# S5 outputs from four products and negated output matrices, in place of two summed states

### What does this kernel compute?

```python
def s5_mix(u, a_re, a_im, b_re, b_im, c_re, c_im, d, log_step, w_glu, b_glu):
    ...
    bu_re = jnp.einsum('blgc,gnc->blgn', uf, bbar_re)
    bu_im = jnp.einsum('blgc,gnc->blgn', uf, bbar_im)
    ...
    _, _, s_re, s_im = lax.associative_scan(_complex_affine_combine, elems, axis=1)
    y = (jnp.einsum('blgn,gcn->blgc', s_re, c_re.astype(F32))
         - jnp.einsum('blgn,gcn->blgc', s_im, c_im.astype(F32))
         + d.astype(F32) * uf)
    y = jax.nn.gelu(y.reshape(B, L, MIX_W))
    y = y * jax.nn.sigmoid(y @ w_glu.astype(F32) + b_glu.astype(F32))
    return y.astype(u.dtype)
```

### What does the change do?

The sums of the products are left out. The outputs' matmuls take the four products themselves, two to a real part and two to an imaginary part. One of the four enters with a minus, so the real parts of the two output matrices are held a second time, negated (`NEG`), made once ahead of the loop. The products get a second buffer in place of the states' two, and VectorE's wait for the outputs of two steps ago moves ahead of the products.

```diff
-    S = k.sb("s5_states", [P, 2, 2, LC], s)
+    QQ = [Q, k.sb("s5_products", [P, 2, 2, LC], s)]
+    NEG = k.sb("s5_c_negated", [P, 2, ST * 32], s)
...
             t(scl[:, 1], scl[:, 1], X[:, 0], ALU.subtract).then_inc(e.sem, e.tick())
+            v.tensor_scalar(NEG[:, 0], sc[:, 0], -1.0, None, ALU.mult).then_inc(e.sem, e.tick())
+            v.wait_ge(e.sem, e.now())
+            v.tensor_scalar(NEG[:, 1], scl[:, 0], -1.0, None, ALU.mult).then_inc(e.sem, e.tick())
             v.wait_ge(e.sem, e.now())
             v.sem_inc(ready.sem, 1)
...
-                for c in range(2):
-                    pe.matmul(k.PS[m % 2][r, 0:LC], SC[:, c, i, :], S[:, i % 2, c, :], start=(c == 0), stop=(c == 1),
+                q, w = QQ[i % 2], slice(32 * i, 32 * i + 32)
+                for n, (c, x, a) in enumerate(((SC[:, 0, i, :], 0, 1), (NEG[:, 0, w], 1, 0), (SC[:, 1, i, :], 0, 0),
+                                               (SC[:, 1, i, :], 1, 1))):
+                    pe.matmul(k.PS[m % 2][r, 0:LC], c, q[:, x, a, :], start=(n == 0), stop=(n == 3),
                               tile_position=(0, 32 * (i % 4)))
-                for c in range(2):
-                    mm = pe.matmul(y[r, 1:LC], SCL[:, c, i, :], S[:, i % 2, c, 0:LC - 1], start=False, stop=(c == 1),
+                for n, (c, x, a) in enumerate(((SCL[:, 0, i, :], 0, 1), (NEG[:, 1, w], 1, 0), (SCL[:, 1, i, :], 0, 0),
+                                               (SCL[:, 1, i, :], 1, 1))):
+                    mm = pe.matmul(y[r, 1:LC], c, q[:, x, a, 0:LC - 1], start=False, stop=(n == 3),
                                    tile_position=(0, 32 * (i % 4)))
                 mm.then_inc(summed.sem, 1)
...
-                for c in range(2):
-                    t(Q[:, c], cs, Z[:, c:c + 1, :].to_broadcast([P, 2, LC]), ALU.mult).then_inc(e.sem, e.tick())
-                v.wait_ge(e.sem, e.now())
                 if i >= 2:
                     v.wait_ge(summed.sem, summed.at(i - 1))
-                t(S[:, i % 2, 0, :], Q[:, 0, 1, :], Q[:, 1, 0, :], ALU.subtract).then_inc(e.sem, e.tick())
-                t(S[:, i % 2, 1, :], Q[:, 0, 0, :], Q[:, 1, 1, :], ALU.add).then_inc(e.sem, e.tick())
+                for c in range(2):
+                    t(QQ[i % 2][:, c], cs, Z[:, c:c + 1, :].to_broadcast([P, 2, LC]), ALU.mult).then_inc(e.sem, e.tick())
                 v.wait_ge(e.sem, e.now())
                 v.sem_inc(turned.sem, 1)
```

### What does the profiler show before the change?

How to read it: one execution, slowest core, us unless ns; L and a number is a source line. 1 busy time by engine, 2 the same in 40 slices (tenths; PEclk the granted TensorE clock), 3 DMA queues, 4 the chain that set the end, 5 groups by cost and what they waited for, 6 DMA issues and landing times. The chain is left out here.

```text
span 3292.3 us, 49467 instructions
## 1 busy us (share of the span) xinstructions
PE 3083.2 (94%) x19874; PEld 2475.1 (75%) x19874; DVE 1660.9 (50%) x2636; ACT 1155.4 (35%) x1824; POOL 565.9 (17%) x500
## 2 busy tenths in 40 slices
PE   7988999999989999998989899999979999799998
PEld 5666766877657888676767788888868888678886
DVE  5644596554246764335663432322357877643332
ACT  4211354542123222345773311111253554432221
POOL 0000021011023441241552200000142232000000
PEclk9999999999989999998999999999999999899999
DMA  3476111223302222301000112112122111122222
GB/s 135 173 261 254 65 63 62 77 77 128 141 26 77 103 81 85 110 23 55 2 1 27 52 39 90 57 40 84 39 104 71 65 58 65 59 95 77 103 88 79
DMA packets 34146, 271.00 MB, mean 82 GB/s; under 512 B 3200, under 2 KB 5760, under 8 KB 14720
## 3 DMA queue, kind: packets, MB, share of 16 engines
q1 hardware_dynamic: 33920, 267.85, 22.7%
HBM read 263.64 MB, written 4.19 MB: 81 GB/s over the span
## 5 line engine op out<-in xcount | busy, mean ns | idle before, releaser
L751 PE MATMUL banks<-normed_high,weights_high 128*128 128x512 f32 (+1 forms) x2168 | 802.8, 379 | 27.8 <-DVEq L544 8.4
L751 PE MATMUL banks<-normed_low,weights_high 128*128 128x512 f32 (+1 forms) x2168 | 789.6, 372 | 0.0
L308 DVE TENSOR_TENSOR weights_low<-ring,weights_high 128x1024 fp32r<-128x1024 f32 (+2 forms) x281 | 329.1, 1171 | 728.3 <-ACTq L420 711.3
L418 ACT ACTIVATE weights_high<-ring 128x1024 fp32r<-128x1024 f32 (+2 forms) x335 | 339.7, 1014 | 1009.1 <-PE banks L751 770.3
L751 PEld LDWEIGHTS banks<-normed_high,weights_high 128*128 128x128 f32 x2168 | 411.7, 190 | 119.1 <-issue 17.3
L751 PE MATMUL banks<-normed_high,weights_low 128*128 128x512 f32 (+1 forms) x2168 | 498.1, 371 | 1.5 <-DVEq L440 1.5
L751 PEld LDWEIGHTS banks<-normed_low,weights_high 128*128 128x128 f32 x2168 | 411.8, 190 | 78.5 <-issue 4.6
L751 PEld LDWEIGHTS banks<-normed_high,weights_low 128*128 128x128 f32 x2168 | 380.9, 189 | 78.1 <-DVEq L440 2.4
L685 POOL TENSOR_TENSOR latent_total<-latent_total,latent_square 128x512 f32<-128x512 f32 x42 | 62.6, 1490 | 1188.3 <-ACTq L664 1188.3
L751 PE MATMUL banks<-ffn_hidden_high,weights_high 128*128 128x512 f32 (+1 forms) x704 | 251.2, 366 | 0.0
L751 PE MATMUL banks<-ffn_hidden_low,weights_high 128*128 128x512 f32 (+1 forms) x704 | 251.1, 366 | 0.0
(11 more groups left out here) (610 smaller groups left out, 4816.4 us busy)
## 6 DMA issues: line engine op xcount, KB each, us to landing
ring<-in_ada SPq DMA_DIRECT2D x48, 1024.0 KB, 6.9
ring<-in_ffn_up SPq DMA_DIRECT2D x22, 2048.0 KB, 8.2
ring<-in_hgrn SPq DMA_DIRECT2D x16, 1536.0 KB, 6.3
ring<-in_ffn_down SPq DMA_DIRECT2D x16, 1408.0 KB, 5.9
ring<-in_gates SPq DMA_DIRECT2D x6, 2048.0 KB, 8.3
ring<-in_wo SPq DMA_DIRECT2D x6, 2048.0 KB, 8.2
ring<-in_ffn_up2a SPq DMA_DIRECT2D x4, 2048.0 KB, 8.0
ring<-in_ffn_up2b SPq DMA_DIRECT2D x4, 2048.0 KB, 8.0
```

What stands on the lines that cost most here:

```text
L308: e.eng.tensor_tensor(out, x, hi.bitcast(F32), ALU.subtract).then_inc(e.sem, e.tick())
L418: e.eng.activation(self.by_k(k.WH), self.source(), ACT.Copy).then_inc(e.sem, e.tick())
L751: mm = pe.matmul(ps[:, 0:y.shape[-1]], w, y, start=(kk == 0 and n == 0), stop=(kk == kt - 1 and n == len(every) - 1))
```

### How fast was the old version?

| | |
|---|---|
| Time, median of 3 runs | 3300.1 us (3295.83 to 3305.32) |
| The profiled execution's own time | 3294.39 us |
| Its span in the trace | 3292.3 us |
| TensorE (PE) busy | 3083.2 us, 94% |
| VectorE (DVE) busy | 1660.9 us, 50% |
| ScalarE (ACT) busy | 1155.4 us, 35% |
| GpSimd (POOL) busy | 565.9 us, 17% |
| First and last start of the sums that form the states | 441.5 us and 544.6 us |

### What was predicted before the run?

The prediction took TensorE to bound the S5 loop: 3300 us, plus 29.4 for added matmuls, minus 2.5 for TensorE's waits for VectorE, gave 3327 us, with a range of 3317 to 3335.

### What happened to the run time?

The edit cost 0.78% of the run time.

The kernel after takes 3326.38 us, median of 4 runs (3320.97 to 3327.03), against 3300.81 us of the kernel before, measured beside it in 4 runs. The ratio is 1.0078, with a 95% interval of 1.0065 to 1.0091: slower by 25.6 us. The profiled execution took 3326.83 us, with a span of 3324.8 us.

A forecast was written before the change was run, and what follows sets the result against it.

The forecast's parts named there:

- TensorE paces the loop: S5 loop, about 441 to 545 us: TensorE busy 101.4 of 104 us, so a step lasts as long as TensorE's work.
- The price of an added matmul: S5 loop outputs: doubling a step's eight matmul records, 1.84 us, adds 1.84 us a step, 29.4 us over 16 steps.
- The price goes by the columns: S5 loop outputs: the moving operands keep their width and type, so doubling the records adds 1.84 us a step.
- VectorE's saving mostly lengthens its own idle time: S5 loop: dropped sums, 6.8 and 6.7 us, only lengthen VectorE's idle time, except 2.5 us taken back where TensorE waited.
- the strongest rival: S5 loop: VectorE's chain paces the steps, 13.5 us come off, near 3288 us; chance of faster by over 0.3%: 0.02.
- The two negations ahead of the loop and the first step's shorter chain cancel: Ahead of the S5 loop: negations cost about a microsecond; the first step's VectorE chain is shorter by as much.
- The sum: Whole kernel: 3300 + 29.4 - 2.5 = 3327 us, slower by 0.8%.

### Why was the prediction right?

**TensorE paces the loop, so work added there is paid in full.** Right but for some 2 us, and the main cause of the outcome. TensorE was busy for 101.4 of the loop's 104 us before the change. With the output matmuls doubled and VectorE's sums left in place the kernel took 3328.0 us against 3301.5 us, interval of the ratio 1.0059 to 1.0097, and the kernel after took 3326.4 us against 3300.8 us: the slowdown of 25.6 us comes from the 64 added fp32 matmuls, four a step.

**The price of an added matmul, 1.84 us for four, 29.4 us in all.** Slightly too high. It was read in the kernel before as the distance from the first output matmul's start to the next drive's. In the kernel after, with the outputs doubled, the same distance is 3.56 us, 1.72 more, and 16 x 1.72 makes 27.5 us. So 0.12 us of the 1.84 don't double; why they stand there wasn't tried. The Trainium skill's page "FP8 and Floating Point Precision", section "TensorE Precision Notes", says that true fp32 takes four passes through the array. The trace agrees: 256 columns take 0.43 us in this loop at full granted clock, level 2.4 GHz, which is four cycles a column (0.43 us x 2.4 GHz / 256 = 4.0).

**The price goes by the columns.** The prediction took the width as unchanged and doubled the time. With the added matmuls cut to 64 of 256 columns and their number kept, the outputs of a step took 0.44 us more in place of 1.72, and the kernel 3307.0 us against 3301.5 us, where the full columns made it 3328.0 us.

**VectorE's saving mostly lengthens its own idle time, 2.5 us come back.** Right that the saving is worth little, but it isn't what gave time back in the kernel after. With the sums dropped and TensorE's work as before, the kernel took 3297.8 us against 3301.5 us, 3.6 us less (interval 0.3 to 6.6 us), and the loop was 2.8 us shorter; VectorE's wait for the next drive grew to 13.7 us, about the 13.5 us of the sums. So the strongest rival, VectorE's chain as the pace of the steps, which asked for 3288 us, fell. In the kernel after, the middle steps (from the second drive of the loop to the start of the last outputs, 14 steps' outputs in between) took 122.9 us where they had taken 100.7 us, 22.2 us more in place of 14 x 1.72 = 24.1 us: some 1.8 us came back, about what TensorE had waited there for VectorE, 1.6 us by the profile before. But with the output matmuls doubled and the sums kept the same stretch took 122.7 us, and its profile names no wait of TensorE for VectorE in those steps. The longer steps of TensorE hide those waits by themselves, whether or not VectorE saves its sums.

**The two negations ahead of the loop and the first step's shorter chain cancel, about a microsecond each.** Right. The negations took 0.42 and 0.43 us on VectorE. From the first drive matmul to the first matmul that waits for VectorE's first step (that of `s_direct`, just ahead of the outputs) it was 10.15 us before and 10.13 us after; with neither the negations nor the sums it was 9.35 us.

**The sum.** From its first drive matmul to the first matmul of the layer behind it, the loop grew from 116.10 to 142.52 us, 26.4 us, against 26.9 us forecast. By its parts: 27.5 us for the added matmuls, where the forecast had 29.4; about 1.8 us back from the waits in the middle steps, where it had 2.5; and two terms that it didn't have. About 1.7 us came on top because the first step's outputs fell into a stretch at a lower granted clock (a mean of 0.62 of full), and about 0.9 us came back at the end, where TensorE had waited 0.87 us for ScalarE's curves, behind their table load of 1.28 us, and with longer outputs no longer does. The four differences are -1.9, +0.7, +1.7 and -0.9 us and nearly cancel, so the closeness of the forecast is partly luck. The lower clock and the wait at the end were read from one profile of each kernel and weren't tried by runs of their own; that the change causes the lower clock there isn't shown.

### What carries over to other kernels?

To move sums into a matmul's accumulation is no gift: here it swapped 0.85 us of VectorE per step for 1.72 us of TensorE, and TensorE paced the loop. TensorE's longer steps also hid the few waits that the saving on VectorE would have ended. Price both sides by the engine that paces: by distances from start to start, in fp32 by the columns that stream, not by the number of instructions. An engine that is 92% busy (96 of 104 us) can still be off the path: the run with its work taken away and nothing else changed tells it, and gave 3.6 us for 13.5 us of work.

### What did the runs show of the hardware?

The granted clock in the loop's opening differs between profiles, and where the low stretch falls decides what it costs. Busy time by engine and granted clock (third column from the end) in the opening of the kernel before:

```profile
432.20:441.30 9.10, 9.07 (x28) 6.41 (x28) 8.32 (x16) 6.58 (x10) 0.00 (x0) 0.62 0.62 230
441.30:444.80 3.50, 2.46 (x10) 1.09 (x10) 3.10 (x7) 0.89 (x2) 2.19 (x2) 1.00 0.02 5
```

and of the kernel after:

```profile
436.00:442.00 6.00, 5.93 (x28) 4.46 (x28) 5.40 (x12) 5.47 (x9) 0.00 (x0) 1.00 0.95 336
442.00:446.10 4.10, 0.00 (x1) 0.00 (x1) 3.77 (x7) 1.11 (x2) 0.00 (x0) 1.00 0.05 20
446.10:450.00 3.90, 3.90 (x11) 1.73 (x12) 3.64 (x4) 2.30 (x4) 3.63 (x2) 0.62 0.02 4
```

Before, the low clock (mean 0.62 of full, so partly at 1.2 GHz) met the gate's matmuls, which are done ahead of VectorE's first chain anyway, and cost nothing: TensorE still waited 1.07 us for VectorE, and up to that wait's end the opening took 10.15 us, as against 10.13 us after. After, the gate ran at full clock, TensorE then stood idle for 4.17 us, and the low stretch met the outputs behind it: they took from 446.73 to 451.98 us, 5.25 us, where the run with doubled matmuls and the sums kept, whose outputs ran at full clock, took 3.56 us. That 1.7 us is nearly all of the 1.9 us by which the kernel after's loop is longer than that run's. The run with the narrow added matmuls shows it again. TensorE stood idle for 2.66 us ahead of its first outputs, and the stretch of the outputs was at half clock, 1.2 GHz:

```profile
447.70:453.30 5.60, 5.60 (x19) 2.64 (x19) 5.30 (x6) 3.07 (x5) 3.90 (x2) 0.50 0.01 3
```

There the first step's outputs took 4.39 us, where a step at full clock took 2.28. Why the low stretch lies elsewhere in each profile stays open.

Weight loads hid better than expected. Eight added records of 64 columns cost 0.44 us a step, 0.055 us each, while the loads of their 32-column matrices stand at 113 ns each in the trace of that run:

```profile
L2011 PEld LDWEIGHTS banks<-s_states,s_c 128*32 128x32 f32 x128 | 9.7, 113 | 9.7 <-issue 6.6
```

But the 16 loads of a step make 1.8 us, which still fits into the 2.28 us that its outputs take; whether narrow matmuls alone would wait for their loads isn't shown.
